# Four key tiles moved into the second attention of a two-block layer kernel, keys and queries exchanged in memory, block inverses in six steps

## The chip, the cores and the metric

The kernel runs on one core of one Trainium2 chip. The metric is the device time of one execution in microseconds; three runs of the kernel before gave 2400.55, 2401.21 and 2404.32 us, median 2401.21. One further execution was profiled: 2397.66 us, with a span from its first to its last instruction of 2396.0 us.

## The reference, cut to what matters

Two transformer blocks run one after the other on 512 tokens of width 1024, all in fp32. The first block is a convolution branch beside a latent attention and a gated convolutional feed-forward. The second block, which the change touches, has a token mixer with two branches and then a mixture of 32 experts.

```
proj = h @ w_in                       # h: 512 x 1024, 24 column tiles of 128 are the delta net's q, k, v
y_att = dsa_attention(...)            # 8 heads, top 128 keys of each query, softmax
qkv = silu(causal_conv(qkv, conv_w))  # width 4: out[t] = sum over s of w[3-s] * in[t-s]
q, k = l2_normalize(q), l2_normalize(k)
A = where(tril_strict, (k * beta) k^T * decay, 0)      # one 64 x 64 block for each head and chunk
sol = triangular_solve(I + A, rhs)                     # the kernel inverts 32 x 32 blocks and merges them
state = scan over chunks(...)                          # the delta rule
```

## The kernel before, in words

Each engine has its own written list of instructions, and semaphores tie the lists together; there is no scheduler. A plan (`Plan`, `plan_second`) numbers the TensorE jobs in the order in which TensorE runs them. Job n writes PSUM bank n modulo 8, so a job waits until the job eight before it has been emptied by ScalarE or VectorE. The weights of the projections come as 53 chunks of 2 MB through a ring of four buffers, in the order of the jobs that use them. A product of one column tile (`gemm`) is eight fp32 matmuls of 128x512, and the trace shows each fp32 matmul as two MATMUL instructions, so a tile is 16 of them.

The part of the second block around the change runs in this order.

1. The projections for the attention, then the keys (`kh`) and values (`vh`). ScalarE copies each out of its bank (`put`, L1386).
2. The second attention, a loop over 32 pairs of a query tile t (128 tokens) and a head, with two more turns to empty the pipeline. In turn i TensorE does the scores s2(i) (L1138), turns the probabilities of i-1 (p2, L1146) and multiplies those of i-2 with the values (o2, L1156). VectorE scales the scores and takes the maximum (L1683, L1686), ScalarE takes the exponential (L1434) and copies the turned probabilities (L1386), VectorE divides o2 by the sum (L1693, L1699). Widths grow with t from 128 to 512 columns. After the eight heads of a query tile TensorE turns the result y (y2, L1165), which has to wait for the last head's division. In every fourth turn it also turns a part of x (L1175). Before the loop ScalarE computes three small functions of the decay (L1423 to L1427, `a_soft`), for which VectorE waits before it begins the loop.
3. GpSimd writes the attention's result to memory (L1990), and when that has landed it builds the masks in the room that is then free (L1993 to L2018, semaphore `masks`). VectorE waits for the masks before the delta net.
4. The delta net's 24 tiles (`DC_ORDER`: keys 8 to 15, queries 0 to 7, values 16 to 23). For each, TensorE does the product `dc`; ScalarE scales the last tap of the convolution (L1498), VectorE adds the three others (L1796), ScalarE applies SiLU (L1500) and for keys and queries squares (L1507), whose sums over tokens TensorE does two tiles later (`l2`, L1216). At tile 3 TensorE waits for the masks and does `G`, the running sums of the decay (L1225, L1226). From tile 10 on come the decays, the products of keys with keys and of keys with queries (L1196).
5. From tile 15 on VectorE inverts the 32x32 blocks in 31 row steps (`block_inverses`, L1773, L1776), five steps after each tile, and two transposes (L1779, L1780). ScalarE spreads the inverses out again (`expand`, L1485) after tiles 22 and 23. Then TensorE merges the blocks (`P0`, `vt` at L1244, `Y0` and so on), starting with P0 of the first two of eight batches, which wait for their `expand`.
6. The scan over four pairs of chunks, the gates and the output, and last the 32 experts, whose weights SyncE loads part by part as TensorE lets each place go (L2393).

The tile loop of the delta net, as TensorE has it:

```python
for i, t in enumerate(DC_ORDER):
    gemm("dc", t, lambda k: h[:, k, :], DT)
    if 2 <= i < 18:
        ...                      # l2 of tile i - 2: waits for squares2
    if i == 3:
        pe.wait_ge(c.sem("masks"), 1)
        ...                      # G
```

Of the kernel before, what the change touches and what calls it, by code (L numbers as in the profile page):

```python
# [25 lines left out]
P = 128  # L26
# [19 lines left out]
class Plan:  # L46


    def __init__(self):
        self.blocks = []  # L50
        self.jobs = []
        self.number = {}
        self.emptied = {}
        self.count = {"act": 0, "dve": 0}
        self.first = {}
        self.last_user = {}

    def weights(self, blocks):
# [8 lines left out]

    def job(self, name, i, engine, blocks=None, shared=None):
# [12 lines left out]
        for c in range(at // CHUNK, (at + many - 1) // CHUNK + 1):  # L81
            self.last_user[c] = n
# [7 lines left out]
def span(a, n=P):  # L90
    return ("cols", a, n)
# [175 lines left out]
class Core:  # L267
# [50 lines left out]
    def bank(self, name, i):  # L318

        return self.ps[:, self.plan.number[name, i] % BANKS, :]  # L320

    def reused(self, name, i):

        return self.plan.number[name, i] >= BANKS

    def bank_free(self, name, i):

        return self.put_away(*self.plan.jobs[self.plan.number[name, i] - BANKS][:2])

# [553 lines left out]
C_G = C_Z + D  # L883
DC_ORDER = tuple(range(8, 16)) + tuple(range(8)) + tuple(range(16, 24))
BLK = 32
# [7 lines left out]
def queries_at(i):  # L893

    return {13: (0, 2), 14: (4, 6), 16: (1, 3), 17: (5, 7)}.get(i, ())


# [10 lines left out]
def plan_second(p):  # L908
# [23 lines left out]
    for i in range(n + 2):  # L932
        if i < n:
            p.job("s2", i, "dve")
        if 1 <= i <= n:
            p.job("p2", i - 1, "act")
        if i >= 2:
            p.job("o2", i - 2, "dve")
            if (i - 2) % HA == HA - 1:
                for f in range(2):  # L940
                    p.job("y2", (i - 2) // HA * 2 + f, "act")
        if turns_x(i):
            p.job("xt", i // 4, "act")
    for i, t in enumerate(DC_ORDER):
        p.job("dc", t, "dve", column_blocks(w, D, span(C_DN + t * P)))
        if 2 <= i < 18:
            p.job("l2", DC_ORDER[i - 2], "act")
# [97 lines left out]
def squares_view(c, i):  # L1045
    return c.view((W_ + 1024, W_ + 1536, QE_, QE_ + 512)[i % 4], S)


# [20 lines left out]
def second_pe(c, pe):  # L1069
# [61 lines left out]
    for i in range(n + 2):  # L1131
        if i < n:
            t, hd = i // HA, i % HA
            pe.wait_ge(*c.bank_free("s2", i))
            bank = c.bank("s2", i)
            pe.wait_ge(*c.put_away("qa", hd))
            pe.wait_ge(*c.put_away("kh", hd))
            pe.matmul(bank[:, 0:(t + 1) * P], qa[:, hd, t * P:(t + 1) * P], kh[:, hd, 0:(t + 1) * P],  # L1138
                      start=True, stop=True).then_inc(done, 1)
        if 1 <= i <= n:  # L1140
# [39 lines left out]
    g = tokens(c.small, G_S)  # L1180
    q, k_, v_ = c.view(Q_, DH, S), c.view(K_, DH, S), c.view(V_, DH, S)
    st = c.view(ST_, DH, P)
# [23 lines left out]

    for i, t in enumerate(DC_ORDER):
        gemm("dc", t, lambda k: h[:, k, :], DT)
        if 2 <= i < 18:
            u = DC_ORDER[i - 2]  # L1210
            pe.wait_ge(*c.bank_free("l2", u))
# [3 lines left out]
            for k in range(TT):  # L1215
                m = pe.matmul(bank[:, k:k + 1], squares_view(c, i - 2)[:, k * P:(k + 1) * P], c.ones[:, 0:1],  # L1216
                              start=True, stop=True)
# [82 lines left out]
    yT, mg = c.view(K_, DT, S), c.view(V_, DT, S)  # L1300
    pe.wait_ge(c.sem("y_back"), 16)
# [71 lines left out]
def second_act(c, a):  # L1373
# [40 lines left out]
    for i in range(HA):  # L1414
        put("qa", i, qa[:, i, :])
    for i in range(HA):
# [4 lines left out]
    araw, tmp, tmp2 = sm[:, ARAW_S:ARAW_S + 32], sm[:, TMP_S:TMP_S + 32], sm[:, TMP2_S:TMP2_S + 32]  # L1421
    a.wait_ge(c.sem("a_abs"), 1)
    a.activation(tmp, tmp, ACT.Exp, scale=-1.0)  # L1423
    a.drain()
    a.activation(tmp, tmp, ACT.Ln, bias=1.0)
    nal = sm[:, NALOG_S:NALOG_S + 32]
    a.activation(nal, nal, ACT.Exp).then_inc(sem("a_soft"), 1)  # L1427
    n = HA * TT
    staged = c.view(QI_, 2, D)
    for i in range(n + 2):  # L1430
# [10 lines left out]
        if 1 <= i <= n:  # L1441
            j = i - 1
            w = (j // HA + 1) * P
            if j >= 2:
                a.wait_ge(*c.finished("o2", j - 2))
            put("p2", j, probT[:, j % 2, 0:w], cols=w)
        if i >= 2 and (i - 2) % HA == HA - 1:
            t = (i - 2) // HA
            for f in range(2):
# [3 lines left out]
                             ACT.Copy).then_inc(c.emptied("act", "y2", 2 * t + f), 1)  # L1453

    qkv, q = c.view(Q_, 24, S), c.view(Q_, DH, S)

# [32 lines left out]
    for i, t in enumerate(DC_ORDER):  # L1489
        a.wait_ge(*c.finished("dc", t))  # L1490
        bank = c.bank("dc", t)
        w = VECS["conv_w_2"][0] + 4 * t
        if i == 8:
# [4 lines left out]
        a.activation(qkv[:, t, :], bank, ACT.Copy, scale=c.vecs[:, w + 3:w + 4]).then_inc(sem("last_tap"), 1)  # L1498
        a.wait_ge(*c.put_away("dc", t))
        a.activation(qkv[:, t, :], qkv[:, t, :], ACT.Silu).then_inc(sem("qkv_silu"), 1)  # L1500
        if i < 16:
# [3 lines left out]
            if i == 2:  # L1505
                a.wait_ge(c.sem("y_spilled"), 16)
            a.activation(squares_view(c, i), qkv[:, t, :], ACT.Square).then_inc(sem("squares2"), 1)  # L1507
        if 2 <= i < 18:
            u = DC_ORDER[i - 2]
            put("l2", u, tokens(sm, SQ_S if u < 8 else SK_S)[:, :, u % 8], cols=TT)  # L1510
# [12 lines left out]
        for b in decays_at(i - 1):  # L1523
            compact(b)
        if i >= 22:
            expand(i - 22)

# [81 lines left out]
def second_dve(c, v):  # L1609
# [53 lines left out]
    for t in range(3):  # L1663
# [7 lines left out]
    v.scalar_tensor_tensor(sm[:, G_S:G_S + 32], tmp, -1.0, sm[:, NALOG_S:NALOG_S + 32], ALU.mult, ALU.mult) \  # L1671
        .then_inc(sem("g"), 1)
    n = HA * TT
    v.wait_ge(c.sem("causal"), 4)
    for i in range(n + 2):
        if i < n:
# [4 lines left out]
            if i >= 2:  # L1681
# [19 lines left out]

    qkv, q = c.view(Q_, 24, S), c.view(Q_, DH, S)
    k_, v_, st = c.view(K_, DH, S), c.view(V_, DH, S), c.view(ST_, DH, P)
    masks = c.view(MSK_, 9, P)
# [81 lines left out]
    for i, t in enumerate(DC_ORDER):  # L1786
        for b in decays_at(i - 1)[1:]:
            key_products(b)
        for b in queries_at(i - 1):
            query_products(b)  # L1790
        v.wait_ge(*c.finished("dc", t))
        bank = c.bank("dc", t)
        v.wait_ge(c.sem("last_tap"), i + 1)
        w = VECS["conv_w_2"][0] + 4 * t
        for s in (1, 2, 3):
            m = v.scalar_tensor_tensor(qkv[:, t, s:S], bank[:, 0:S - s], c.vecs[:, w + 3 - s:w + 4 - s],  # L1796
                                       qkv[:, t, s:S], ALU.mult, ALU.add)
            if s < 3:
                v.drain()
        m.then_inc(c.emptied("dve", "dc", t), 1)  # L1800
        if i == 4:
# [23 lines left out]
        if i >= 15:  # L1825
            for _ in range(5):
                next(steps, None)
# [136 lines left out]
def second_pool(c, g):  # L1964
# [71 lines left out]
    g.wait_ge(*c.put_away("st", 2 * TT - 1))  # L2036
    g.dma_start(c.view(K_, DT, S), c.y_spill).then_inc(c.sem("y_back"), 16)
    g.wait_ge(*c.put_away("o", 2 * TT - 1))
# [350 lines left out]
def experts_sp(c, sp):  # L2389
# [460 lines left out]
```

## Time and profile before

| what | value |
|---|---|
| median of three runs | 2401.21 us |
| profiled execution, its span | 2397.66 us, 2396.0 us |
| TensorE busy | 2273.0 us, 95% |
| VectorE, ScalarE, GpSimd busy | 805.2, 454.0, 114.9 us |
| DMA, mean over the span | 161 GB/s |
| mean granted TensorE clock | 0.975 |

The stretch of the second attention is 1157.5 to 1235.9 us of the span, that of the 24 tiles 1235.9 to 1440.9 us. Rows of the timeline give the start, the length and the engine, the number of merged instructions, and in brackets the idle time before and what ended it. Matmuls overlap in the trace, so the distance from start to start is what a series of them takes, not the sum of their lengths.

### The profile page before, as it was taken

Reading aid. Unit: us, or ns where it says so; the run is one execution under the profiler, and the core shown is the slowest. Engines: PE = TensorE matmul, PEld = TensorE weight load, DVE = VectorE, ACT = ScalarE, POOL = GpSimd, SP = SyncE. Lnnn points to the kernel's source line nnn. Section 1 sums busy time; section 2 is a strip of 40 time slices with the busy share of each in tenths; the row PEclk is TensorE's granted clock in tenths of the full one; section 3 lists DMA queues with packets and bytes.
Section 4 is the critical chain, followed back from the end, with each engine's and each line's share of the span. In section 5 each row is a group of like instructions: output and inputs, shape, how many; then the busy total and the mean of one; then the engine's idle time right before and its main releaser. Section 6 shows DMA issues by size and latency. Waiting matters only on the chain.

```text
span 2396.0 us, 21317 instructions
## 1 busy us (share of the span) xinstructions
PE 2273.0 (95%) x8192; PEld 1158.6 (48%) x8192; DVE 805.2 (34%) x1513; ACT 454.0 (19%) x941; POOL 114.9 (5%) x210
## 2 busy tenths in 40 slices
PE   6988999999999999999789998999999899999997
PEld 2435644434444444354555658744444544445443
DVE  2587511124445400229343684310004411111114
ACT  2023410111111100131533726300000100000002
POOL 0000000000000000000010200000000100000001
PEclk8998999999999999999999999999999899999999
DMA  4218111313444321111111110231123499999997
GB/s 187 85 56 290 36 70 70 114 70 141 166 150 149 132 71 70 70 71 71 53 57 67 71 50 22 93 114 70 70 105 158 187 390 427 426 426 427 427 427 309
DMA packets 37894, 386.18 MB, mean 161 GB/s; under 512 B 6233, under 2 KB 6361, under 8 KB 17817
## 3 DMA queue, kind: packets, MB, share of 16 engines
q1 hardware_dynamic: 23328, 318.43, 32.9%
q0 software_dynamic: 14176, 49.06, 6.1%
q10 hardware_dynamic: 289, 17.30, 2.1%
q8 instruction: 68, 1.11, 0.2%
q14 instruction: 33, 0.27, 0.0%
HBM read 370.59 MB, written 35.68 MB: 170 GB/s over the span
## 4 chain that ended last, share of the span: by engine, by line
PE 85%; DVE 5%; DMA 5%; issue 2%; DVEq 1%; ACT 1%; SPq 0%; ACTq 0%
PE banks L399 32%; PE banks L1089 23%; PE banks L2328 7%; DMA arena<-in_experts 5%; PE banks L1196 4%; PE banks L2450 4%; PE banks L2341 4%; PE banks L1319 2%; PE banks L408 1%; DVE arena L718 1%; PE banks L468 1%; PE banks L452 1%; PE banks L459 1%; PE banks L1127 1%; PE banks L1216 1%
## 5 line engine op out<-in xcount | busy, mean ns | idle before, releaser
L399 PE MATMUL banks<-arena,ring 128*128 128x512 f32 x1856 | 807.1, 597 | 20.2 <-DVE arena L671 15.3
L399 PEld LDWEIGHTS banks<-arena,ring 128*128 128x128 f32 x1856 | 355.5, 192 | 469.5 <-issue 449.9
L1089 PE MATMUL banks<-arena,ring 128*128 128x512 f32 x1296 | 565.9, 598 | 6.0 <-ACT arena L1391 6.0
L1089 PEld LDWEIGHTS banks<-arena,ring 128*128 128x128 f32 x1296 | 247.0, 192 | 309.6 <-issue 307.8
L1386 ACT ACTIVATE arena<-banks 128x512 f32<-128x512 f32 (+3 forms) x153 | 79.8, 533 | 410.9 <-PE banks L1089 337.6
L2450 PEld LDWEIGHTS banks<-arena 128*128 128x128 f32 x1024 | 119.0, 195 | 28.0 <-issue 26.7
L2450 PE MATMUL banks<-arena 128*128 128x128 f32 x1024 | 125.1, 282 | 3.3 <-issue 2.1
L2328 PE MATMUL banks<-ring,arena 128*64 128x512 f32 x528 | 118.6, 597 | 4.3 <-DMA ring<-in_experts 3.7
L2328 PE MATMUL banks<-arena 128*64 128x512 f32 x496 | 112.6, 603 | 4.9 <-DMA arena<-in_experts 4.9
L1196 PE MATMUL banks<-arena 128*128 128x128 f32 x768 | 92.5, 279 | 7.4 <-issue 6.8
L1196 PEld LDWEIGHTS banks<-arena 128*128 128x128 f32 x768 | 89.3, 194 | 9.4 <-issue 8.0
L2593 DVE TENSOR_TENSOR arena<-arena,banks 128x256 f32<-128x256 f32 x32 | 13.5, 421 | 222.8 <-ACT arena L2556 222.8
L824 DVE SCALAR_TENSOR_TENSOR arena<-banks,vecs,arena 128x511 f32<-128x511 f32 x44 | 33.0, 749 | 160.2 <-ACT arena L648 160.2
L648 ACT ACTIVATE arena<-banks,vecs 128x512 f32<-128x512 f32 x44 | 34.2, 777 | 263.7 <-PE banks L399 263.7
L718 DVE SCALAR_TENSOR_TENSOR arena<-arena,vecs 128x512 f32<-128x512 f32 x120 | 82.1, 746 | 1.6
L2341 PE MATMUL banks<-arena 128*64 128x512 f32 x336 | 75.8, 593 | 0.9 <-DVE arena L2604 0.9
L1796 DVE SCALAR_TENSOR_TENSOR arena<-banks,vecs,arena 128x511 f32<-128x511 f32 (+2 forms) x72 | 53.8, 747 | 63.6 <-PE banks L1216 39.8
L2328 PEld LDWEIGHTS banks<-arena 128*64 128x64 f32 x496 | 35.7, 138 | 73.3 <-issue 73.2
L2328 PEld LDWEIGHTS banks<-ring,arena 128*64 128x64 f32 x528 | 36.8, 137 | 70.4 <-issue 69.7
L2538 ACT ACTIVATE arena<-banks 128x256 f32<-128x256 f32 x64 | 21.1, 381 | 216.6 <-PE banks L2450 216.6
L2066 DVE CUSTOM_DVE_ANT_0 arena<-arena 128x1024 f32<-128x1024 f32 x48 | 58.7, 1222 | 3.4
L1319 PE MATMUL banks<-ring,arena 128*128 128x512 f32 x128 | 56.0, 595 | 1.6 <-DVE arena L1918 1.6
(346 smaller groups left out, 1726.5 us busy)
## 6 DMA issues: line engine op xcount, KB each, us to landing
ring<-in_stream SPq DMA_DIRECT2D x53, 2048.0 KB, 7.9
arena<-in_experts SPq DMA_DIRECT2D x52, 2048.0 KB, 24.7
ring<-in_experts SPq DMA_DIRECT2D x44, 2048.0 KB, 22.9
arena<-in_w_adaT POOLq DMA_DIRECT2D x48, 512.0 KB, 4.6
expert_results<-arena POOLq DMA_DIRECT2D x60, 128.0 KB, 7.5
arena<-modulation_rows POOLq DMA_DIRECT2D x5, 512.0 KB, 10.2
arena<-in_xT SPq DMA_DIRECT2D x2, 1024.0 KB, 6.1
first_result<-arena POOLq DMA_DIRECT2D x4, 512.0 KB, 2.9
```

The source lines that it names most:

```text
L399: m = pe.matmul(bank, c.weight(at + k), rhs(k), start=k == 0, stop=k == tiles - 1)
L648: a.activation(tmp[:, 2 * (t % 2) + j, :], bank, ACT.Identity, bias=c.vec("ffn_dw_b", f), scale=c.vecs[:, w + 1:w + 2]).then_inc(c.sem("mi ...
L718: m = v.scalar_tensor_tensor(cv[:, t, :], u[:, t, j:j + S], w, cv[:, t, :], ALU.mult, ALU.add)
L1089: m = pe.matmul(bank, c.weight(at + k), rhs(k), start=k == 0, stop=k == tiles - 1)
L1196: return pe.matmul(out, lhsT, rhs, start=start, stop=stop)
L1319: m = pe.matmul(bank, mg[:, k, t * P:(t + 1) * P], c.weight(at + DT * k + 4 * f, 4), start=k == 0, stop=k == DT - 1)
L1386: a.activation(out, bank[:, 0:cols], func, **kw).then_inc(c.emptied("act", name, i), 1)
L1796: m = v.scalar_tensor_tensor(qkv[:, t, s:S], bank[:, 0:S - s], c.vecs[:, w + 3 - s:w + 4 - s], qkv[:, t, s:S], ALU.mult, ALU.add)
L2066: v.tensor_tensor_reduce(out=product, in0=bufs[:, i % 4, :], in1=row, scale=1.0, scalar=0.0, op0=ALU.mult, op1=ALU.add, accum_out=c.mod[:, ...
L2328: m = pe.matmul(out[side * SLOTS:(side + 1) * SLOTS], row, w[:, k, side, :], start=d == 0, stop=d == DT - 1)
L2341: m = pe.matmul(out[side * SLOTS:(side + 1) * SLOTS], row, w[:, f, side, :], start=f == 0, stop=f == 3)
L2450: m = pe.matmul(c.ps[:, T_BANK + side, k * P:(k + 1) * P], htok[:, t, d * P:(d + 1) * P], slots[:, t, :], start=t == 0, stop=t == TT - 1)
```

## The change

Four of the eight key tiles (12 to 15) are no longer computed after the attention but during it: turn i of the attention, from 1 to 32, does one of their 32 fp32 matmuls right behind the scores. The bank of the tile in progress is held for eight turns while the other jobs rotate through the seven left; in the last of the eight turns ScalarE scales the last tap and VectorE adds the three others. In the tile loop these four tiles then have no product; their `l2` sums come in pairs after tiles 4 and 5. Keys and queries exchange their rooms in the arena (`DK_`, `DQ_`). The three functions of the decay move to between the copies of `kh`. The block inverses take six steps after each tile instead of five, and `expand` comes one tile earlier. One expert load waits for the last `bd` product instead of the last `ba` product; the queries now lie in its place.

```diff
-DC_ORDER = tuple(range(8, 16)) + tuple(range(8)) + tuple(range(16, 24))
+DC_EARLY = (12, 13, 14, 15)
+DC_ORDER = DC_EARLY + (8, 9, 10, 11) + tuple(range(8)) + tuple(range(16, 24))
+DC_LATE = tuple(t for t in DC_ORDER if t not in DC_EARLY)
...
+def norms_at(i):
+    return {4: (0, 1), 5: (2, 3)}.get(i, (i - 2,) if 6 <= i < 18 else ())
+def early_part(i):
+    return divmod(i - 1, DT) if 1 <= i <= DT * len(DC_EARLY) else (None, None)
...
+DK_, DQ_ = Q_, K_
...
@@ second_pe, attention, behind s2 @@
+        e, k = early_part(i)
+        if e is not None:
+            u = DC_EARLY[e]
+            if k == 0:
+                pe.wait_ge(*c.bank_free("dc", u))
+            at = c.plan.first["dc", u] + k
+            if k == 0 or at % CHUNK == 0:
+                pe.wait_ge(*c.landed(at))
+            m = pe.matmul(c.bank("dc", u), c.weight(at), h[:, k, :], start=k == 0, stop=k == DT - 1)
+            if k == DT - 1:
+                m.then_inc(done, 1)
...
@@ second_pe, tile loop @@
-        gemm("dc", t, lambda k: h[:, k, :], DT)
-        if 2 <= i < 18:
-            u = DC_ORDER[i - 2]
+        if t in DC_LATE:
+            gemm("dc", t, lambda k: h[:, k, :], DT)
+        for n in norms_at(i):
+            u = DC_ORDER[n]
...
@@ second_act, copies of kh @@
+    a.wait_ge(c.sem("a_abs"), 1)
     for i in range(HA):
         put("kh", i, kh[:, i, :])
+        if i == 1:
+            a.activation(tmp, tmp, ACT.Exp, scale=-1.0)
+        if i == 3:
+            a.drain()
+            a.activation(tmp, tmp, ACT.Ln, bias=1.0)
+        if i == 5:
+            a.activation(nal, nal, ACT.Exp).then_inc(sem("a_soft"), 1)
...
@@ second_act, attention, behind the copy of p2 @@
+        e, k = early_part(i)
+        if k == DT - 1:
+            first_tap(DC_EARLY[e])
...
@@ second_act, tile loop @@
-        if i >= 22:
-            expand(i - 22)
+        if i in (21, 22):
+            expand(i - 21)
...
@@ second_dve, attention, behind the maximum, ahead of the division @@
+        e, k = early_part(i)
+        if k == DT - 1:
+            other_taps(DC_EARLY[e], e)
...
@@ second_dve, tile loop @@
         if i >= 15:
-            for _ in range(5):
+            for _ in range(6):
                 next(steps, None)
...
@@ experts_sp @@
-    sp.wait_ge(*c.finished("ba", DT - 1))
+    sp.wait_ge(*c.finished("bd", DT - 1))
     load(2, 0)
```

TensorE's list from the end of the attention, before: the two turns of y, three tiles, the first sums, a fourth tile, its sums, and then the running sums `G`, the first instruction that waits for the masks.

```order
L1165 MATMUL banks<-ident,arena 128x128 [waits emptied_dve,emptied_act]
L1165 MATMUL banks<-ident,arena 128x128 x3
L1089 MATMUL banks<-arena,ring 128x512 [waits weights2,emptied_dve]
L1089 MATMUL banks<-arena,ring 128x512 x7
L1089 MATMUL banks<-arena,ring 128x512 [waits weights2,emptied_act]
L1089 MATMUL banks<-arena,ring 128x512 x7
L1089 MATMUL banks<-arena,ring 128x512 [waits weights2,emptied_dve]
L1089 MATMUL banks<-arena,ring 128x512 x7
L1216 MATMUL banks<-ones,arena 128x1 [waits squares2,emptied_act]
```

The same place now, where L1220 is the turn of y, L1281 and L1282 are `G`, L1133 is a tile and L1272 are the sums of squares:

```order
L1220 MATMUL banks<-ident,arena 128x128 [waits emptied_dve]
L1220 MATMUL banks<-ident,arena 128x128 x3
L1281 MATMUL banks<-small,arena 128x8 [waits g,emptied_dve,masks]
L1282 MATMUL banks<-small,ones 128x8
L1281 MATMUL banks<-small,arena 128x8
L1282 MATMUL banks<-small,ones 128x8
...
L1133 MATMUL banks<-arena,ring 128x512 [waits weights3,emptied_act]
L1133 MATMUL banks<-arena,ring 128x512 x7
L1272 MATMUL banks<-ones,arena 128x1 [waits squares2,emptied_dve]
```

The products that stood between y and the first wait for the masks are gone, and the wait for the masks is now the next thing behind y.

VectorE's list in turns 8 and 9 of the attention, before, where L1683 and L1686 are scaling and maximum, L1693 and L1699 the division of the turn two before:

```order
L1683 SCALAR_TENSOR_TENSOR arena<-banks,arena 128x256
L1686 TENSOR_REDUCE small<-arena 128x1
L1693 RECIPROCAL small<-small 128x1
L1699 TENSOR_SCALAR arena<-banks,small 128x128
L1683 SCALAR_TENSOR_TENSOR arena<-banks,arena 128x256
L1686 TENSOR_REDUCE small<-arena 128x1
L1693 RECIPROCAL small<-small 128x1
L1699 TENSOR_SCALAR arena<-banks,small 128x128
```

The same two turns now (L1763, L1766, L1776 and L1782 are those four, L1747 the three taps):

```order
L1763 SCALAR_TENSOR_TENSOR arena<-banks,arena 128x256
L1766 TENSOR_REDUCE small<-arena 128x1
L1747 SCALAR_TENSOR_TENSOR arena<-banks,vecs,arena 128x511
L1747 SCALAR_TENSOR_TENSOR arena<-banks,vecs,arena 128x510
L1747 SCALAR_TENSOR_TENSOR arena<-banks,vecs,arena 128x509
L1776 RECIPROCAL small<-small 128x1
L1782 TENSOR_SCALAR arena<-banks,small 128x128
L1763 SCALAR_TENSOR_TENSOR arena<-banks,arena 128x256
L1766 TENSOR_REDUCE small<-arena 128x1
L1776 RECIPROCAL small<-small 128x1
L1782 TENSOR_SCALAR arena<-banks,small 128x128
```

The three taps stand ahead of two divisions, and the second of these is the one for which the turn of y waits; the same holds in turns 16 and 24, and in turn 32 without scores.

## Rows read from the trace of the kernel before

**Rows 1.** Windows, attention and tiles: PE, PEld, DVE, ACT, POOL busy, PEclk, DMA
```profile
1157.50:1235.90 78.40, 60.43 (x370) 46.10 (x369) 44.44 (x130) 43.80 (x118) 2.16 (x4) 0.93 0.07 28
1235.90:1440.90 205.00, 202.72 (x722) 110.33 (x720) 108.84 (x214) 88.06 (x162) 21.25 (x41) 1.00 0.19 72
```
**Rows 2.** Waits of TensorE in the attention: total, times, longest
```profile
PE banks L1165 <- DVE arena L1699: 3.7, 4, 1.1
```
**Rows 3.** Timeline, the start of the attention on ScalarE and TensorE
```profile
1140.51 0.60 ACT L1386 ACTIVATE arena<-banks 128x512 f32<-128x512 f32 x1 [1.12 <-PE banks L1089]
1158.29 1.28 ACT L1423 ACT_TABLE_LOAD   x1
1164.68 0.45 PE L1146 MATMUL banks<-ident,arena 128*128 128x128 f32 x1 [6.60 <-ACT arena L1434]
```
**Rows 4.** Timeline, one turn of the last query tile on TensorE without a wait
```profile
1222.63 1.02 PE L1138 MATMUL banks<-arena 128*128 128x512 f32 x2
1223.49 0.60 PE L1146 MATMUL banks<-ident,arena 128*128 128x128 f32 x4
1223.92 1.06 PE L1156 MATMUL banks<-arena 128*128 128x128 f32 x8
1224.82 1.02 PE L1138 MATMUL banks<-arena 128*128 128x512 f32 x2
```
**Rows 5.** Timeline, one turn on VectorE and ScalarE, then the four taps
```profile
1208.72 0.69 DVE L1683 SCALAR_TENSOR_TENSOR arena<-banks,arena 128x512 f32<-128x512 f32 x1 [0.16 <-PE banks L1138]
1209.51 0.69 DVE L1686 TENSOR_REDUCE small<-arena 128x1 f32<-128x512 f32 x1
1210.22 0.72 ACT L1434 ACTIVATE arena<-arena,small 128x512 f32<-128x512 f32 x1 [0.56 <-DVE small L1686]
1210.94 0.47 ACT L1386 ACTIVATE arena<-banks 128x384 f32<-128x384 f32 x1
1258.66 0.67 ACT L1498 ACTIVATE arena<-banks,vecs 128x512 f32<-128x512 f32 x1
1259.43 2.40 DVE L1796 SCALAR_TENSOR_TENSOR arena<-banks,vecs,arena 128x511 f32<-128x511 f32 x3 [2.05 <-ACT arena L1498]
```
**Rows 6.** Windows elsewhere: a wait of 3.33 us, one of 10.19 us
```profile
831.50:832.00 0.50, 0.50 (x2) 0.19 (x1) 0.50 (x2) 0.00 (x0) 0.00 (x0) 0.73 0.00 0
835.00:835.50 0.50, 0.50 (x2) 0.19 (x2) 0.36 (x3) 0.00 (x0) 0.00 (x0) 0.85 0.00 0
36.00:38.00 2.00, 2.00 (x6) 0.89 (x5) 0.00 (x0) 0.00 (x0) 0.00 (x0) 0.89 0.00 0
```
**Rows 7.** Timeline, the same two waits on TensorE
```profile
30.54 19.91 PE L399 MATMUL banks<-arena,ring 128*128 128x512 f32 x39 [10.19 <-DVE arena L671]
830.99 9.26 PE L399 MATMUL banks<-arena,ring 128*128 128x512 f32 x17 [3.33 <-DVE arena L830]
```
**Rows 8.** Timeline, from the attention's end to the masks
```profile
1235.89 20.77 PE L1089 MATMUL banks<-arena,ring 128*128 128x512 f32 x48
1254.27 0.91 DVE L1784 MEMSET arena<- 128x1024 f32 x1 [19.42 <-POOL cons L2018]
1259.78 7.11 PE L1089 MATMUL banks<-arena,ring 128*128 128x512 f32 x16
```
**Rows 9.** Timeline, the end of the tiles and the first merges
```profile
1411.77 0.42 DVE L1773 TENSOR_TENSOR arena<-arena 128x252 f32<-128x252 f32 x1
1431.95 1.91 DVE L1780 STREAM_TRANSPOSE arena<-arena 128x1024 f32<-128x1024 f32 x1
1444.96 3.37 ACT L1485 ACTIVATE arena<-arena 32x128 f32<-32x128 f32 x8
1448.43 2.05 PE L1196 MATMUL banks<-arena 128*128 128x128 f32 x8 [6.02 <-issue]
1451.98 8.29 PE L1196 MATMUL banks<-arena 128*128 128x128 f32 x67
```
**Rows 10.** Timeline of SyncE's queue: expert loads issued
```profile
1809.45 1.52 SPq L2393 DMA_DIRECT2D arena<-in_experts  x2
```

More of the change, by code:

```diff
@@ L56, in __init__ @@
         self.last_user = {}
+        self.bank, self.before, self.holder = [], [], {}
+        self.turn, self.held = 0, set()
     def weights(self, blocks):
@@ L66, in align, with next_bank, hold, job @@
             self.blocks.append(None)
-    def job(self, name, i, engine, blocks=None, shared=None):
-        n = len(self.jobs)
+    def next_bank(self):
+        while self.turn % BANKS in self.held:
+            self.turn += 1
+        self.turn += 1
+        return (self.turn - 1) % BANKS
+    def hold(self):
+        bank = self.next_bank()
+        self.held.add(bank)
+        return bank
+    def job(self, name, i, engine, blocks=None, shared=None, bank=None):
+        n = len(self.jobs)
+        if bank is None:
+            bank = self.next_bank()
+        self.held.discard(bank)
+        self.bank.append(bank)
+        self.before.append(self.holder.get(bank))
+        self.holder[bank] = n
         self.jobs.append((name, i, engine))
@@ L318, in bank @@
     def bank(self, name, i):
-        return self.ps[:, self.plan.number[name, i] % BANKS, :]
+        return self.ps[:, self.plan.bank[self.plan.number[name, i]], :]
     def reused(self, name, i):
-        return self.plan.number[name, i] >= BANKS
+        return self.plan.before[self.plan.number[name, i]] is not None
     def bank_free(self, name, i):
-        return self.put_away(*self.plan.jobs[self.plan.number[name, i] - BANKS][:2])
+        return self.put_away(*self.plan.jobs[self.plan.before[self.plan.number[name, i]]][:2])
     def finished(self, name, i):
@@ L934, in plan_second @@
             p.job("s2", i, "dve")
+        j, k = early_part(i)
+        if k == 0:
+            held = p.hold()
+        if k == DT - 1:
+            p.job("dc", DC_EARLY[j], "dve", column_blocks(w, D, span(C_DN + DC_EARLY[j] * P)), bank=held)
         if 1 <= i <= n:
@@ L944, in plan_second @@
     for i, t in enumerate(DC_ORDER):
-        p.job("dc", t, "dve", column_blocks(w, D, span(C_DN + t * P)))
-        if 2 <= i < 18:
-            p.job("l2", DC_ORDER[i - 2], "act")
+        if t in DC_LATE:
+            p.job("dc", t, "dve", column_blocks(w, D, span(C_DN + t * P)))
+        for m in norms_at(i):
+            p.job("l2", DC_ORDER[m], "act")
         if i == 3:
@@ L1046, in squares_view, with taps_view @@
     return c.view((W_ + 1024, W_ + 1536, QE_, QE_ + 512)[i % 4], S)
+def taps_view(c, t):
+    return c.view((DQ_, DK_, V_)[t // DH] + 512 * (t % DH), S)
 def decay_view(c, b):
@@ L1215, in second_pe @@
             for k in range(TT):
-                m = pe.matmul(bank[:, k:k + 1], squares_view(c, i - 2)[:, k * P:(k + 1) * P], c.ones[:, 0:1],
+                m = pe.matmul(bank[:, k:k + 1], squares_view(c, n)[:, k * P:(k + 1) * P], c.ones[:, 0:1],
                               start=True, stop=True)
@@ L1489, in second_act @@
     for i, t in enumerate(DC_ORDER):
[L1490 to L1493, printed above, removed]
+        if i == 4:
             for half in range(2):
@@ L1497, in second_act @@
             a.wait_ge(c.sem("q_decayed"), i - 15)
-        a.activation(qkv[:, t, :], bank, ACT.Copy, scale=c.vecs[:, w + 3:w + 4]).then_inc(sem("last_tap"), 1)
+        if t in DC_LATE:
+            first_tap(t)
         a.wait_ge(*c.put_away("dc", t))
-        a.activation(qkv[:, t, :], qkv[:, t, :], ACT.Silu).then_inc(sem("qkv_silu"), 1)
+        a.activation(taps_view(c, t), taps_view(c, t), ACT.Silu).then_inc(sem("qkv_silu"), 1)
         if i < 16:
@@ L1506, in second_act @@
                 a.wait_ge(c.sem("y_spilled"), 16)
-            a.activation(squares_view(c, i), qkv[:, t, :], ACT.Square).then_inc(sem("squares2"), 1)
-        if 2 <= i < 18:
-            u = DC_ORDER[i - 2]
+            a.activation(squares_view(c, i), taps_view(c, t), ACT.Square).then_inc(sem("squares2"), 1)
+        for m in norms_at(i):
+            u = DC_ORDER[m]
             put("l2", u, tokens(sm, SQ_S if u < 8 else SK_S)[:, :, u % 8], cols=TT)
@@ L1672, in second_dve, with other_taps @@
         .then_inc(sem("g"), 1)
+    q = c.view(DQ_, DH, S)
+    def other_taps(t, n):
+        v.wait_ge(*c.finished("dc", t))
+        bank = c.bank("dc", t)
+        v.wait_ge(c.sem("last_tap"), n + 1)
+        w = VECS["conv_w_2"][0] + 4 * t
+        for s in (1, 2, 3):
+            m = v.scalar_tensor_tensor(taps_view(c, t)[:, s:S], bank[:, 0:S - s], c.vecs[:, w + 3 - s:w + 4 - s],
+                                       taps_view(c, t)[:, s:S], ALU.mult, ALU.add)
+            if s < 3:
+                v.drain()
+        m.then_inc(c.emptied("dve", "dc", t), 1)
     n = HA * TT
@@ L1790, in second_dve @@
             query_products(b)
[L1791 to L1800, printed above, removed]
+        if t in DC_LATE:
+            other_taps(t, len(DC_EARLY) + DC_LATE.index(t))
         if i == 4:
```

27 lines of the change are left out of this document (13 added, 14 removed).

## The prediction

> **What bounds the kernel now.** I read the windows of the two stretches first, then TensorE's waits and its timeline, last the other engines around each wait. In the tile stretch TensorE is busy 202.72 of 205.0 us at full clock [rows 1]: whatever product leaves it makes it shorter. In the attention it is busy 60.43 of 78.4 us, at a mean granted clock of 0.93 [rows 1]. There it waits for the chain scores, maximum, exponential, copy, division, which runs from engine to engine: 6.60 us at the start [rows 3] and 3.7 us in the four turns of y [rows 2], the rest in small pieces. So the change takes products from a stretch that TensorE bounds to one that a chain bounds.
>
> How much room the attention has is read from starts, not from busy time. One turn of the last query tile takes 1224.82 - 1222.63 = 2.2 us of TensorE: 0.86 for the scores, 0.43 for the turned probabilities, 0.90 for eight instructions of o2 [rows 4], so a 128-column instruction costs 0.11 us. The loop has 464 of that width (160 s2, 80 p2, 160 o2, 32 y, 32 x): 464 x 0.11 = 51.0 us of work. The 32 moved matmuls are 64 instructions of 20.77 / 48 = 0.433 us [rows 8]: 27.7 us. Together 78.7 us, against 78.4 us that the loop lasts today. The Trainium skill (Perfetto Trace Analysis, Identifying the Most-Contended Engine) warns that matmul busy time misleads because matmuls are pipelined. By busy time the sum would be 60.4 + 27.7 = 88.1 us; by starts it is 78.7 us, and the rows of one turn side with the starts.
>
> **The change part by part.**
>
> *The decay functions* go from the gap ahead of the loop into the copies of `kh`. There ScalarE works 0.60 us and idles 1.12 us per copy [rows 3]; a function with its table load (1.28 us, and some 0.2 us) overruns one copy by 0.4 us, which eight banks swallow. Without them the first turned probabilities come about 1.8 us after the first scores (0.79 + 0.71 and two handovers) instead of 7.2, and an early matmul fills all but 0.5 us. The clock, which the 6.60 us idle had brought to 1.2 GHz (the 0.93 of rows 1), stays up.
>
> *The products in the loop.* With 0.87 us more per turn TensorE bounds it (3.1 us a turn for the last query tile against 2.65 of the chain today, an estimate from eight turns), so it lasts its work, 0.5 + 78.7 us, plus what it still waits. That is the turn of y. In turn 24 VectorE's list now has three taps between the maximum and the divisions. From the end of scores 24: 0.2 to the scaling, 0.79 to the maximum, 0.71 to the exponential, 0.72 to the copy, 0.4 to the first tap, 0.77 to the other taps, 2.3 for these [rows 5], then the division of 22, scaling and maximum of 25 and the division of 23, about 2.65 us (0.79 and 0.69 from rows 5, the divisions estimated at half a microsecond). Sum 8.5 us. TensorE has in the same time two early matmuls, 7 p2, 12 o2 and one s2: 1.73 + 0.77 + 1.32 + 0.86 = 4.7 us. It waits 3.8 us for y where it waits 0.9 today (3.7 / 4). The same addition gives 4.1 and 4.0 us for the narrower tiles and 3.3 us at the end: 15.2 us. Loop: 0.5 + 78.7 + 15.2 = 94.4 us, 16.0 us more than 78.4.
>
> *The clock after those waits.* A wait of 3.33 us elsewhere was followed by half clock from 831.6 to 835.1, 3.5 us, while TensorE was at work again [rows 6, 7]; waits of up to 1.1 us in this loop were not. Three of the four y waits are followed by bound work, so each costs 1.75 us: +5.3 us. Bounds: 0 if the clock holds, 10 if it stays low 7 us each time.
>
> *The masks.* The 18.4 us from the attention's end to the masks (1235.89 to 1254.27) are covered today by three tiles of 6.93 us; the next tile starts at 1259.78 [rows 8]. Now `G`, which waits for the masks, stands right behind y, and nothing covers it. GpSimd's list is unchanged, so the 18.4 us stay. After them 20 tiles remain, where at 1259.78 there are 21, and one more tile's sums (0.8 us). After a wait of 10.19 us dense products ran 5.5 us at 1.2 GHz (30.54 to 36.2), a loss of 2.7 us [rows 6, 7]. So: 18.4 - 6.9 + 0.8 + 2.7 - 23.9 = -8.9 us, of the 27.7 us that left. SiLU and squares of the four tiles run in the 18.4 us for nothing.
>
> *Six steps.* Today the second P0 waits 6.02 us for the second `expand`, whose last piece ends at 1448.33, and runs at half clock; Y0 starts at 1451.98 [rows 9]. With six steps one step (two instructions of 0.42 us and gaps, 1.0 us) is added after each tile, but VectorE has hardly a gap between tile 16 and the transposes that end at 1433.9 [rows 9], so the inverse comes only by one tile's taps (2.4 us) earlier. The first `expand` then follows tile 21's SiLU at 1434.1, the second tile 22's at 1441.3 and ends at 1444.7, and tile 23's SiLU, which `vt` needs, slips to 1448.5. Y0 starts at 1449.0: -3.0 us, with the clock -3.3. Bounds: 0, if VectorE falls further behind, and -6.4, if the whole wait goes.
>
> *At nothing:* the held bank (seven jobs back is a job of two turns earlier, emptied); the exchange of rooms (same shapes); the expert load, which today leaves at 1809.45, behind others in SyncE's queue [rows 10], when `bd` is over anyway. If one of these lost its cover it would cost a microsecond or two. What follows the merge is released by TensorE, the expert loads too, so a shift there passes to the end.
>
> **Sum:** 16.0 + 5.3 - 8.9 - 3.3 = +9.1 us. On the profiled execution's 2397.7 us that is 2406.8; the median of the runs is 3.5 us above it, so 2401.2 + 9.1 = 2410.3 us.
>
> **The rivals.**
>
> *The loop takes the products in* (faster). The mechanism is TensorE's idle time in the attention, 27.4 us by starts, filled by 27.7 us of work. The price is decided at y: if the twelve taps fit beside TensorE's work, so that y waits 3.7 us as today and the clock holds, the loop lasts 0.5 + 78.7 + 3.7 = 82.9, +4.5 us, and the whole 4.5 - 8.9 - 3.3 = -7.7 us: 2393.5. The Trainium skill (Perfetto Trace Analysis, Optimization Strategy) says that interleaving stretches bound by different engines may help; that is this case. For it: the loop's idle time [rows 1]. Against it: each tap set stands ahead of two divisions.
>
> *The clock holds* (no change). Everything as forecast, but the y waits do not bring it down: +3.8 us, 2405.0. For it: the loop's waits of 1.1 us did not; against: the 3.33 us wait did.
>
> *The merge gains nothing and the clock stays low longer* (slower). The six steps only push tile 23's taps back, -0, and the clock takes 7 us to return each time; after the 6.60 us wait it was longer still (0.07 x 78.4 / 0.5 = 11 us at half clock, part of it idle [rows 1]): 16.0 + 10 - 8.9 = +17.1: 2418.3.
>
> **How the numbers follow.** Forecast 0.55 (its own range 2406 to 2414), loop takes them in 0.09, clock holds 0.20, merge gains nothing 0.16. A difference under 0.2% (4.8 us, so 2396.4 to 2406.0) is what timing cannot tell from none. Slower: nearly all of the forecast and the last, 0.70; within: the clock case and the forecast's lower edge, 0.21; faster: 0.09. The range goes from 2400, between the first two rivals, to 2419, just past the last.
>
> **What would show it.** In the changed profile: TensorE's wait ahead of the loop is under 1 us and the clock there 1.00; the four waits for y are 3 to 4 us each and followed by half clock; from the end of y to `G` TensorE stands 18 us, then some 5 us at half clock; the loop is 94 to 100 us long and the stretch from its end to the last tile 196 us; the waits of P0 and `vt` are together about 5 us without half clock. The forecast is wrong if y waits about 1 us, if `G` starts less than 15 us after y, or if the loop is shorter than 88 us.

## The result and the profile after

The changed kernel took 2412.16 us (median of 6 runs, 2410.35 to 2415.37) beside 2403.09 us of the kernel before (6 runs, 2400.55 to 2404.32); the ratio is 1.0041, 95% interval [1.003, 1.0051]. A second series gave 2411.48 beside 2403.76 us, 1.003 [1.002, 1.0041]. So it is slower, by 7 to 10 us; forecast were 9.1 us and 2410.3 us. The profiled execution took 2412.03 us (span 2410.4), 14.4 us more than that of before, which was 5.4 us under its own median; 2.4 us of the 14.4 lie ahead of the second attention, and are there already in the first block, which the change does not touch (the attention started between 1157.5 and 1162.0 us in the eleven profiles of this study).

Windows of the kernel after: the attention, from there to the first merge product, and to the first turned keys. Columns as in [rows 1], with the length first.
```profile
1159.85:1260.29 100.44, 85.35 (x433) 59.26 (x431) 53.09 (x140) 42.03 (x116) 2.17 (x4) 0.93 0.11 43
1260.29:1455.19 194.90, 179.13 (x658) 101.00 (x657) 99.96 (x202) 84.89 (x157) 21.32 (x41) 0.94 0.17 65
1455.19:1483.89 28.70, 24.53 (x177) 23.71 (x176) 12.84 (x24) 16.56 (x36) 0.00 (x0) 0.82 0.01 3
```
Against [rows 1] the attention grew by 22.0 us (78.4 to 100.4), and the stretch behind it shrank by 10.5 (205.4, counted to the first merge product, to 194.9). The third stretch lasted 28.9 us before: 0.2 less now. TensorE's mean clock in the stretch of tiles fell from 1.00 to 0.94, and it is idle for 15.8 us there, where it was idle for 2.3 us [rows 1].

TensorE's waits from 1150 to 1500 us, total, times and longest:
```profile
PE banks L1281 <- POOL cons L2092: 15.8, 1, 15.8
PE banks L1220 <- DVE arena L1782: 8.3, 4, 4.3
PE banks L1192 <- DVE arena L1747: 6.4, 2, 3.2
PE banks L1251 <- issue: 3.2, 2, 3.0
PE banks L1300 <- ACT arena L1565: 0.9, 1, 0.9
PE banks L1201 <- ACT arena L1500: 0.4, 1, 0.4
```
The last row is what remains of the 6.60 us at the start [rows 3]. The second answers to the 3.7 us of [rows 2]; the third is new: the first early matmul of tiles 14 and 15 (L1192) waits for VectorE's taps (L1747) of the tile before, because the bank that is held next is the one that this tile has just filled. The first row is the masks: `G` (L1281) stands idle for GpSimd.

Timeline of TensorE there, and of GpSimd after and before:
```profile
1276.22 0.60 PE L1281 MATMUL banks<-small,arena 128*128 128x8 f32 x2 [15.77 <-POOL cons L2092]
1279.66 9.50 PE L1133 MATMUL banks<-arena,ring 128*128 128x512 f32 x16
```
```profile
1261.70 0.53 POOL L2064 DMA_DIRECT2D attention_result<-arena  x1 [7.06 <-ACT arena L1521]
1268.28 0.31 POOL L2067 MEMSET arena<- 128x256 f32 x1 [6.05 <-DMA attention_result<-arena]
```
```profile
1237.30 0.53 POOL L1990 DMA_DIRECT2D attention_result<-arena  x1 [4.63 <-ACT arena L1452]
1246.12 0.31 POOL L1993 MEMSET arena<- 128x256 f32 x1 [8.29 <-DMA attention_result<-arena]
```
From the attention's end to `G` it is 15.9 us, not 18.4 as before [rows 8]. The spill of y takes 6.6 us (1261.70 to 1268.28) where it took 8.8 (1237.30 to 1246.12). `G` itself takes 3.4 us (1276.22 to 1279.66), and the first tile behind it 9.3 us instead of 6.9, both at half clock (1.2 GHz, the lower of the clock's two levels, 0.50 in the windows).

### The profile page after: what moved, and what is told of

Its sections match the earlier page's. It is cut to its first block, busy times and chain, and to the rows that moved or that the text cites. A ratio compares the mean times of both kernels' runs of the same rounds, so it can differ in the third digit from the quotient of the medians.

```text
span 2410.4 us, 21318 instructions
## 1 busy us (share of the span) xinstructions
PE 2281.2 (95%) x8192; PEld 1166.3 (48%) x8192; DVE 805.4 (33%) x1513; ACT 453.9 (19%) x941; POOL 114.7 (5%) x210
## 4 chain that ended last, share of the span: by engine, by line
PE 85%; DVE 6%; DMA 5%; DVEq 1%; issue 1%; ACT 1%; POOL 0%; POOLq 0%; SPq 0%; ACTq 0%
PE banks L420 32%; PE banks L1133 21%; PE banks L2402 7%; PE banks L1251 4%; PE banks L2524 4%; PE banks L2415 4%; DMA arena<-in_experts 3%; PE banks L1375 2%; DMA ring<-in_experts 1%; PE banks L489 1%; PE banks L429 1%; PE banks L1192 1%; PE banks L473 1%; DVE arena L739 1%; DVE arena L1747 1%
## 5 line engine op out<-in xcount | busy, mean ns | idle before, releaser
L420 PE MATMUL banks<-arena,ring 128*128 128x512 f32 x1856 | 806.4, 596 | 20.2 <-DVE arena L692 15.3
L420 PEld LDWEIGHTS banks<-arena,ring 128*128 128x128 f32 x1856 | 354.7, 191 | 469.6 <-issue 450.0
L1133 PE MATMUL banks<-arena,ring 128*128 128x512 f32 x1232 | 540.0, 599 | 6.0 <-ACT arena L1447 6.0
L1133 PEld LDWEIGHTS banks<-arena,ring 128*128 128x128 f32 x1232 | 235.3, 192 | 297.0 <-issue 294.5
L1442 ACT ACTIVATE arena<-banks 128x512 f32<-128x512 f32 (+3 forms) x153 | 79.9, 533 | 406.3 <-PE banks L1133 333.1
L1747 DVE SCALAR_TENSOR_TENSOR arena<-banks,vecs,arena 128x511 f32<-128x511 f32 (+2 forms) x72 | 53.8, 748 | 76.4 <-ACT arena L1492 35.5
## 6 DMA issues: line engine op xcount, KB each, us to landing
arena<-in_experts SPq DMA_DIRECT2D x52, 2048.0 KB, 26.1
```

What stands on the lines that cost most here:

```text
L420: m = pe.matmul(bank, c.weight(at + k), rhs(k), start=k == 0, stop=k == tiles - 1)
L1133: m = pe.matmul(bank, c.weight(at + k), rhs(k), start=k == 0, stop=k == tiles - 1)
L1442: a.activation(out, bank[:, 0:cols], func, **kw).then_inc(c.emptied("act", name, i), 1)
L1747: m = v.scalar_tensor_tensor(taps_view(c, t)[:, s:S], bank[:, 0:S - s], c.vecs[:, w + 3 - s:w + 4 - s], taps_view(c, t)[:, s:S], ALU.mult, ...
```

## The experiments

Each kernel was timed beside the kernel before. The stretches, read from the timelines, in us:

| kernel | attention | to first merge product | to first turned keys | ratio to before |
|---|---|---|---|---|
| before | 78.4 | 205.4 | 28.9 | |
| changed | 100.4 | 194.9 | 28.7 | 1.0041 |
| 1: G three tiles later | 100.4 | 176.6 | 27.7 | 0.9962 |
| 2: taps spread | 83.7 | 194.8 | 25.8 | 0.9962 |
| 3: both | 83.7 | 176.6 | 26.1 | 0.9897 |
| 4: no products moved | 71.1 | 204.7 | 27.6 | 0.9963 |
| 5: decay functions only | 71.1 | 205.5 | 28.9 | 0.9969 |
| 6: as 3, five steps | 83.7 | 177.2 | 28.3 | 0.9903 |
| 7: another bank held | 100.7 | 194.9 | 26.0 | 1.0028 |
| 8: changed, again | 100.6 | 194.9 | 28.7 | 1.0030 |
| 9: as 3, eight steps | 83.8 | 176.6 | 30.7 | 0.9890 |

**1. Is the wait for the masks a loss of its own?** `G` and what hangs on it, on ScalarE and VectorE as well, go three tiles later, and VectorE's own wait for the masks too.
```
-        if i == 3:
+        if i == 6:
             pe.wait_ge(c.sem("masks"), 1)
...
-    v.wait_ge(c.sem("masks"), 1)
     v.wait_ge(*c.finished("xt", 2 * TT - 1))
...
+        if i == 6:
+            v.wait_ge(c.sem("masks"), 1)
+            v.memset(c.view(ST_, DH * P), 0.0).then_inc(sem("state0"), 1)
```


> The change, with G (the cumulated decays) three tiles later: TensorE's and VectorE's waits for the masks stand behind tiles 8, 9 and 10 (steps 4 to 6) and no longer ahead of them; nothing is left out. Theory (the products that were moved had covered the wait for the masks; now 15.8 us of TensorE are empty there and half clock follows): two tiles of 6.9 us fit into the wait and the half clock behind it goes, so 13 to 17 us less than the changed kernel, 2395 to 2399 us, and the wait ahead of G falls from 15.8 to under 4 us. Rival (the stretch is set by VectorE and ScalarE, which have the squares and taps to do either way, so the wait only changes its name): 0 to 4 us less, 2408 to 2412 us.

Measured: 2391.11 us (2389.49 to 2397.91), ratio 0.9962 [0.995, 0.9974]: 0.79% under the changed kernel's first series, 19 us. The wait for the masks is gone, and the stretch is 18.3 us shorter:
```profile
1258.53 8.73 PE L1133 MATMUL banks<-arena,ring 128*128 128x512 f32 x16
1267.10 1.84 PE L1272 MATMUL banks<-ones,arena 128*128 128x1 f32 x16
1285.21 0.37 PE L1281 MATMUL banks<-small,arena 128*128 128x8 f32 x2
1287.00 7.11 PE L1133 MATMUL banks<-arena,ring 128*128 128x512 f32 x16
```
```profile
1258.53:1435.09 176.56, 176.56 (x659) 98.92 (x658) 99.87 (x202) 84.72 (x157) 21.31 (x41) 0.99 0.19 72
```
TensorE has no idle time left in this stretch: 176.56 of 176.56 us. The theory holds, and gave too little (2395 to 2399 us): it counted two tiles into the wait and kept a rest of up to 4 us, but all 15.8 us filled, and 2.5 us of busy time for the same work (179.13 - 176.56) went with them. That is a balance of two half clocks. In the changed kernel `G` and the tile behind it lose 4.0 us (3.44 us against 1.79 for `G` here, 9.33 against 6.95 for the tile); here the first tile behind y loses 1.6 (1258.53 to 1267.10, 8.57 us).

**2. Do the three taps in a row make the loop long?** The same taps, one in each of three later turns, behind the division; the plan counts the bank as emptied with the third and holds it until then.
```
-        e, k = early_part(i)
-        if k == DT - 1:
-            other_taps(DC_EARLY[e], e)
...
                 .then_inc(c.emptied("dve", "o2", j), 1)
+        u, s = late_tap(i)
+        if s:
+            other_taps(u, DC_EARLY.index(u), (s,))
+    other_taps(DC_EARLY[-1], len(DC_EARLY) - 1)
```


> The change, with VectorE's three taps of tiles 12, 13 and 14 taken one by one behind the divisions of the next three turns (10 to 12 of each eight) and those of tile 15 behind the last division; the bank stays held until the last tap; nothing is left out. Theory (the loop grew by 22 us because the three taps in a row stand ahead of a division and of the emptying of the bank, 14.7 us of waits in all, with some 5 us of half clock behind them): waits ahead of the y transposes 1 to 1.5 us each, no wait for the held bank, no half clock in the loop, loop 82 to 88 us and 12 to 18 us less than the changed kernel, 2394 to 2400 us. Rival (the loop is as long as it is because TensorE has 16 us of products more to do, or because VectorE is full): loop 95 to 100 us, 0 to 5 us less, 2407 to 2412 us.

Measured: 2391.91 us (2390.89 to 2394.57), 0.9962 [0.9949, 0.9975], 2 us below the theory's range. Its waits in the attention, and its window:
```profile
PE banks L1236 <- DVE arena L1796: 2.1, 4, 0.5
PE banks L1198 <- DVE arena L1763: 1.4, 1, 1.4
PE banks L1217 <- ACT arena L1516: 0.4, 1, 0.4
```
```profile
1158.01:1241.75 83.74, 79.86 (x433) 55.29 (x431) 51.04 (x139) 41.69 (x116) 2.17 (x4) 1.00 0.14 52
```
The loop gets 16.7 us shorter with all its products in it and nine of the twelve taps: 11.2 of wait (100.44 - 85.35 against 83.74 - 79.86) and 5.5 of half clock (85.35 - 79.86). The three taps of tile 15 now stand behind the last division, so they fall behind y, under the wait for the masks; VectorE is busy 51.0 us in the loop instead of 53.1. Those 2 us apart, neither TensorE's added work nor VectorE's load made the loop long, but where the taps stood. The four y waits are 2.1 us together, less than the 3.7 of before; the scores (L1198) wait once for 1.4.

**3. Two losses or one?** Both edits.

> Both of the other two edits (G three tiles later; taps spread behind the divisions); nothing is left out. Theory (two losses in two places): the sum, 25 to 33 us less than the changed kernel, 2379 to 2387 us, faster than the kernel before by 16 to 24 us. Rival (one loss in two forms: what is taken from the loop comes back as a longer wait for the masks, since their start hangs on the end of the loop): no better than the better one of the two, 2394 to 2400 us.

Measured: 2375.82 us (2373.57 to 2378.63), 0.9897 [0.988, 0.9914]. That is below the theory's range. The two stretches are those of the single edits to 0.1 us, so the losses are two. (Each tile stretch still has one tile at half clock: behind y in kernel 1, behind `G` in kernel 3.)
```profile
1158.24:1241.97 83.73, 79.84 (x433) 55.35 (x432) 51.05 (x139) 41.70 (x116) 2.17 (x4) 1.00 0.14 51
1241.97:1418.60 176.63, 176.63 (x659) 99.00 (x658) 101.18 (x204) 84.69 (x157) 21.30 (x41) 0.99 0.19 72
```
This kernel beats both, and the kernel before by 25 us by the ratio (26 by the medians). From the start of the attention to the first merge product it lasts 260.3 us; before 283.8.

**4 and 5. What do the other edits give without the products?** The kernel before with the decay functions among the head copies, and in 4 also six steps and the expansion at 21 and 22.
```
     for i in range(HA):
         put("kh", i, kh[:, i, :])
+        if i == 1:
+            a.activation(tmp, tmp, ACT.Exp, scale=-1.0)
...
-            for _ in range(5):
+            for _ in range(6):
```


> The kernel before with the decay functions among the head copies and with six steps of the inverse to a tile and the expansion at tiles 21 and 22, but with all the products where they were; nothing is left out. Theory (the products that were moved cost more than they give, the other edits gain): 6.6 us of wait ahead of the attention and the half clock behind it go (9 us), the inverse gives 0 to 3, so 9 to 12 us less than before, 2391 to 2394 us, and moving the products costs 18 to 21 us. Rival (the half clock and the time of the wait come back later, at the masks or in the merges): 0 to 5 us less, 2398 to 2403 us.

> The kernel before with the decay functions among the head copies and nothing else of the change; nothing is left out. Theory (the 6.6 us wait ahead of the attention and the half clock behind it are what the change gained at its start): loop 71 us instead of 78.4, the stretch of tiles 205 us as before, from the end of the tiles to the first turned keys 29.3 us as before; 2394 to 2397 us, 6 to 8 us less than before. Rival (the start gives nothing by itself, and the kernel without moved products owed its gain to the six steps): 2400 to 2403 us.

Measured: 4 took 2393.33 us, 0.9963 [0.9949, 0.9976]; 5 took 2395.54 us, 0.9969 [0.9958, 0.998]. The decay functions alone bring 0.31%, 7.4 us: what the trace shows as 7.3 us of the attention (78.4 to 71.1), at full clock now:
```profile
1161.23:1232.34 71.11, 57.66 (x369) 43.45 (x368) 44.02 (x128) 39.20 (x112) 2.16 (x4) 1.00 0.08 31
```
And the products, put where the change put them, cost 1.0041 - 0.9963 = 0.78%, some 19 us (16 by the second series); placed as in 3 they bring 0.9963 - 0.9897 = 0.66%, 16 us. The six steps: 2.2 us from the attention's end to the turned keys (204.7 + 27.6 against 205.5 + 28.9), 0.06% in the timing, inside the intervals.

**6. The six steps where the clock comes back soon.** As 3, with the five steps of before and the expansion at tiles 22 and 23.

> G three tiles later and taps spread, as in the run that had both, but with five steps of the inverse to a tile and the expansion at tiles 22 and 23, as in the kernel before; nothing is left out. Theory (the six steps take 2 to 3.3 us off the wait ahead of the first merge, as long as the clock comes back there): 29 us instead of 26.0 from the end of the tiles to the first turned keys, 2377 to 2380 us, 2 to 4 us more than with six. Rival (the wait ahead of the merge is set by something else, so that the steps are hidden): 2374 to 2377 us.

Measured: 2376.28 us (2375.97 to 2382.99), 0.9903 [0.9886, 0.9919]. The timing does not tell it from 3, and lies in the rival's range. The trace does: the wait ahead of the second merge product is that of [rows 9] again, and the two stretches are 2.8 us longer.
```profile
1426.55 2.05 PE L1267 MATMUL banks<-arena 128*128 128x128 f32 x8 [6.02 <-issue]
```

**7. Is the held bank's wait a loss of its own?** As the changed kernel, but one bank is passed over, so that tiles 14 and 15 do not get the bank that the tile before has just filled; behind the loop the rotation is put back in step.
```
     def hold(self):
+        if self.turn % BANKS == self.last_held:
+            self.turn += 1
+            self.skipped += 1
-        bank = self.next_bank()
+        bank = self.last_held = self.next_bank()
```


> The change, with the held bank of tiles 14 and 15 not the one that the tile before has just filled but the next in turn (one bank is passed over); nothing is left out. Theory (what costs is that the taps stand ahead of the division; which wait of TensorE shows it, the held bank's or that of the y transposes, makes no difference): the two waits of the early products for the held bank (6.4 us) go, the y waits at those two places grow from 0.5 to 3.5 to 4.5 us each, sum of the waits 13 to 16 us, 2409 to 2414 us. Rival (the held bank's wait is a loss of its own, and the time comes from that): y waits stay 0.5 us, 6 to 10 us less, 2402 to 2406 us.

Measured: 2409.51 us (2407.31 to 2411.86), 1.0028 [1.0016, 1.0039].
```profile
PE banks L1224 <- DVE arena L1786: 14.7, 4, 4.3
```
8.3 + 6.4 in the changed kernel, 14.7 here, all of it at y, and the loop is as long. The bank's wait only took the place of y's; the wait belongs to VectorE's list.

**8. Does the clock's return vary?** The changed kernel again.

> The changed kernel itself, once more, for one question: in its profile the clock stays at half for 10 us at the first merge, and the six steps come to 0.6 us there; with other waits ahead of the same code it stayed 4 us and they came to 3. Theory (how long the half clock lasts varies from one execution to the next): another length in this profile, 25.9 to 28.7 us from the first merge product to the first turned keys; 2408 to 2414 us. Rival (it belongs to this kernel's work): again 10 us and 28.7 us.

Measured: 2411.48 us, 1.003 [1.002, 1.0041]; again 28.7 us, with half clock from 1457 to 1467. The theory falls as far as two executions go; the three half clocks in the loop (3.4, 6.8 and 3.4 us) are the same in both as well, and in kernel 1.

**9. Can the merge's wait be taken off altogether?** As 3, with eight steps and the expansion at 20 and 21.
```
-            for _ in range(6):
+            for _ in range(8):
...
-        if i in (21, 22):
-            expand(i - 21)
+        if i in (20, 21):
+            expand(i - 20)
```


> G three tiles later, taps spread, and eight steps of the inverse to a tile in place of six, with the expansion at tiles 20 and 21 in place of 21 and 22; nothing is left out. Theory (at the first merge TensorE waits 3.1 us for ScalarE's second expansion and 1.0 for the last SiLU, which stands behind it in ScalarE's line): both expansions done before TensorE leaves the tiles, both waits under 1.2 us together, no half clock there, 22 to 23 us from the first merge product to the first turned keys in place of 26.1, 2371 to 2374 us. Rival (the last tile's taps and SiLU set the merge's start, whenever the expansion is done): the wait stays at 3 us ahead of the turned values, 2374 to 2377 us.

Measured: 2378.4 us (2377.11 to 2379.6), 0.989 [0.9875, 0.9905]: no gain on 3. The stretch of the merge is 30.7 us, 4.6 longer. ScalarE there:
```profile
1419.46 0.63 ACT L1581 ACTIVATE arena<-arena 128x512 f32<-128x512 f32 x1 [2.53 <-DVE arena L1763]
1420.00 3.40 ACT L1568 ACTIVATE arena<-arena 32x128 f32<-32x128 f32 x8
1423.42 0.69 ACT L1508 ACTIVATE arena<-banks,vecs 128x512 f32<-128x512 f32 x1
1426.63 0.63 ACT L1581 ACTIVATE arena<-arena 128x512 f32<-128x512 f32 x1 [2.53 <-DVE arena L1763]
1427.17 0.67 ACT L1508 ACTIVATE arena<-banks,vecs 128x512 f32<-128x512 f32 x1
1430.37 0.63 ACT L1581 ACTIVATE arena<-arena 128x512 f32<-128x512 f32 x1 [2.53 <-DVE arena L1763]
```
Tile 19's taps on VectorE, in kernel 3 and here (the attention started 1.9 us later here):
```profile
1396.07 2.39 DVE L1763 SCALAR_TENSOR_TENSOR arena<-banks,vecs,arena 128x511 f32<-128x511 f32 x3
1406.13 2.36 DVE L1763 SCALAR_TENSOR_TENSOR arena<-banks,vecs,arena 128x511 f32<-128x511 f32 x3
```
At the end of the tiles each tile is a handover, ScalarE's first tap, VectorE's three, ScalarE's SiLU, 3.7 us, and the next first tap waits behind the SiLU and, where there is one, the expansion of 3.4 us. The tiles whose products TensorE has long finished queue there. More steps early on VectorE push these handovers back, tile 19's by 8 us, and the turned values wait 6.0 us for the last SiLU (L1581). The rival had the mechanism, the last tile's taps and SiLU, but neither had this price.

## Why the prediction was right, and where it was not

*The decay functions:* right. TensorE's wait ahead of the loop is 0.4 us, the clock there 1.00.

*The loop, +16.0 and +5.3 us:* right, +22.0. Work at full clock is 79.9 us in the kernel with spread taps, forecast 0.5 + 78.7 from starts. By busy time it would have been 88.1, or 85.4 with the 57.7 us that kernel 5 is busy at full clock: the Trainium skill's warning against matmul busy time (Perfetto Trace Analysis, Identifying the Most-Contended Engine) is borne out by that row. The waits behind the taps are 14.7 us for 15.2 forecast, the half clock 5.5 for 5.3. The last is partly luck: the three stretches at half clock were forecast at 3.5 us each and lasted 3.4, 6.8 and 3.4, in part of which TensorE stood idle. Of the four waits of 3 to 4 us that were announced at y only two are there (4.3 and 3.0 us), the other two (3.2 each) are the held bank's. The step that set the held bank at nothing, "seven jobs back is a job of two turns earlier", was wrong for tiles 14 and 15: a bank held for a whole tile stands at the head of the rotation when the next hold is made. Run 7 shows that the sum does not hang on it.

*The masks, -8.9 us:* the mechanism right, -10.5 measured. The words "so the 18.4 us stay" were wrong: the gap is 15.9 us. The spill, which GpSimd's list waits for, was 2.2 us shorter; why, is open (last section). The half clock cost more than the 2.7 us forecast: 4.0 (run 1), 1.65 at `G` and 2.4 at the tile behind it. The row that the 2.7 was taken from was read short as well: a mean clock of 0.89 from 36 to 38 us puts the end of the half clock at 36.4, not 36.2. A wait of 0.4 us ahead of the first merge product went besides. So -8.9 - 2.5 + 1.3 - 0.4 = -10.5: two errors against each other.

*Six steps, -3.3 us:* wrong in this kernel, -0.2. The waits came as announced (3.0 and 0.9 us, "together about 5 us without half clock"); the failed words are the last three. At the first merge half clock lasted 10.2 us, where it had lasted 6.8 before. In the kernel after the windows are
```profile
1458.00:1460.00 2.00, 0.79 (x4) 0.82 (x5) 0.07 (x1) 1.78 (x4) 0.00 (x0) 0.64 0.00 0
1460.00:1464.00 4.00, 3.07 (x15) 2.67 (x15) 3.85 (x6) 0.63 (x1) 0.00 (x0) 0.50 0.00 0
1464.00:1468.00 4.00, 4.00 (x20) 4.00 (x20) 1.20 (x3) 0.60 (x1) 0.00 (x0) 0.50 0.02 4
1468.00:1470.00 2.00, 2.00 (x16) 2.00 (x16) 0.30 (x1) 0.86 (x2) 0.00 (x0) 0.80 0.00 0
```
and in kernel 7, with the same code and waits there,
```profile
1460.00:1462.00 2.00, 0.36 (x2) 0.39 (x3) 0.00 (x0) 1.94 (x5) 0.00 (x0) 0.82 0.00 0
1462.00:1464.00 2.00, 2.00 (x11) 2.00 (x11) 1.50 (x2) 0.25 (x1) 0.00 (x0) 0.50 0.00 0
1464.00:1466.00 2.00, 1.07 (x8) 0.67 (x7) 2.00 (x4) 0.63 (x1) 0.00 (x0) 0.83 0.00 0
```
the clock is back 7 us after the first merge product's start and not 13.6 (1464.7 - 1457.7, 1468.8 - 1455.2, the ends read off the mixed windows), and the stretch is 2.7 us shorter (28.7 and 26.0). With the early return the six steps do give 2.8 us (3 against 6). Why the clock stays low longer in the changed kernel is open.

*The sum.* In the trace +22.0 - 10.5 - 0.2 = +11.3 us from the start of the attention to the turned keys, for 9.1 forecast; the medians say +9.1 and +7.7. Merge and masks missed in opposite directions by 3.1 and 1.6 us, so the agreement to a microsecond is partly luck; the signs and the two large terms are not.

*The rivals.* "The loop takes the products in" priced the loop at 82.9 us if the taps did not stand ahead of y; with the taps spread it lasts 83.7. Its mechanism was sound for the loop, and this change's order of VectorE's list decided against it. "The clock holds" is refuted by 5.5 us. Of "merge gains nothing and the clock stays low longer" the first half came true, by the clock and not by the taps that it named; of the second, 7 us after each wait, one stretch of the loop's three.

The Trainium skill (Perfetto Trace Analysis, Optimization Strategy) says that interleaving stretches bound by different engines may help. Kernel 3 beside kernel 4 agrees (16 us gained), the changed kernel beside 4 does not (19 us lost): the same products, in the same loop.

## What to carry to other kernels

A product that is moved into another loop brings its evacuation with it: look at what it stands ahead of in the other engines' lists, and spread it behind the step that the chain waits for (19 us here). Ask also what the product covered where it was; if it filled a wait, move the waiter as well (19 us here, 35 us with both by the ratios). Count the room in a loop by the starts of its matmuls, not by their busy time.

## What was not expected of the hardware

- After nearly the same two waits at the first merge (2.8 to 3.1 us, then 0.9 to 1.4) half clock lasted 10.2 us in the changed kernel, in both its profiles, 6.8 in kernel 1, and 3.4 in kernels 2, 3 and 7. The Trainium skill (TensorE: Matmul & The Clock Gate, Part 1) says that one kernel shows a different number of slow matmuls at its start from run to run; at the merge here two executions of one kernel agree (10.2 us in both), and different kernels do not.
- The clock fell without any wait. In kernel 3 TensorE is busy without a gap from 1241.97 us on, and behind the sixteen small matmuls of `G` the next tile takes 8.6 us instead of 6.9, as it does in kernels 6 and 9. In kernel 1 the same matmuls stand in the same place, and the clock stays at 1.00. Why it falls is open. Four windows of kernel 3, and the one behind `G` in kernel 1:
```profile
1264.00:1268.00 4.00, 4.00 (x24) 2.80 (x22) 0.79 (x2) 0.69 (x1) 0.00 (x0) 1.00 0.34 66
1268.00:1270.00 2.00, 2.00 (x10) 1.36 (x11) 1.76 (x3) 0.43 (x1) 0.00 (x0) 0.78 0.70 279
1270.00:1272.00 2.00, 2.00 (x4) 0.72 (x3) 0.61 (x1) 1.00 (x4) 0.00 (x0) 0.50 1.03 442
1272.00:1274.00 2.00, 2.00 (x6) 0.90 (x5) 0.00 (x0) 0.00 (x0) 0.00 (x0) 0.87 0.46 197
1287.00:1290.00 3.00, 3.00 (x9) 1.42 (x9) 1.66 (x2) 1.44 (x4) 0.00 (x0) 1.00 0.99 421
```
- The spill of y, 2 MB from GpSimd's queue, took 8.7 to 9.0 us in the three kernels without moved products (before, 4, 5) and 6.6 us in all eight profiles with them, with TensorE at work beside it (kernels 1 and 3) or idle (the changed one). Nothing else is on the move beside it in either; in the trace of before its last 3 us carry 22 GB/s. In the changed kernel it carries 477 GB/s to the end. What makes the difference was not found.
